# A decoder block on 8 cores: the full activations rounded in one ScalarE pass, their rests formed on VectorE in place of GpSimd

## The chip, the cores and the metric
The program runs on the 8 cores of one Trainium2 chip (two dies, cores 0 to 3 and 4 to 7). Each core computes 128 of the 1024 output tokens from its own inputs and exchanges nothing with the others. The metric is the device time in microseconds of the slowest core. Before the change it is 479.18 us, the median of three runs (478.94 to 483.75).

## The reference, cut to what matters
One block on x (1 x 1024 x 1024, float32):
```python
h = rmsnorm(x, norm1_g)                      # gain norm1_g per feature
aq, ak, av, gq, gk, gv, gr, glr, ga, gb = split(h @ w_in)
# attention: 3 groups (window, dilation) = (128,1), (512,4), (2048,16), 4 heads each,
# partial rotary embedding, banded softmax, the groups joined by their denominators
attn_out = dilated_attention_mixer(rope(aq), rope(ak), av)
# gated linear attention, chunks of 64, decay log_sigmoid(glr @ w_gate_lr + b) / 16
gla_out = rmsnorm(gla_chunked(gq, gk, gv, log_a), gla_norm_g) * silu(gr)
mix = sigmoid(ga) * (attn_out @ w_branch_a) + sigmoid(gb) * (gla_out @ w_branch_b)
x = x + mix @ w_out
g, u = split(rmsnorm(x, norm2_g) @ w_ffn_in)
x = x + (silu(g) * u) @ w_ffn_down
return rmsnorm(x, norm_f_g)
```

## The kernel before
**Arithmetic.** Every large product is taken in three parts. An operand a is split into hi, a rounded to the type fp32r, and lo, the rest a - hi, again in fp32r; the product is hi*hi + lo*hi + hi*lo on TensorE. Activations are used before normalisation: the per-token factor 1/rms multiplies results, and only the per-feature gain (norm1_g) is put into the operand.

**Weights.** They come as a stream of units of 128x1024 float32 (512 KB). `unit_plan` fixes the order: k1, gq, v1, q1, k2, q2, v2, q0, k0, v0 with four units each (numbers 0 to 39), then gk0 to gk3, and the rest. For each unit SyncE loads `raw` into a slot (L405) when TensorE is done with the unit that had the slot before. Then ScalarE rounds it to `whi` (L1021, `round_until`), VectorE subtracts to get `wlo` (L1376, `split_until`), and TensorE multiplies. There are 6 slots until the decayed scores are done and more after that. How far ahead each engine prepares is written out in its program: `ahead(name)` goes on to 3 units past the last of that name.

**Two sets of activations.** `h3_hi`/`h3_lo` are the 256 tokens that dilations 4 and 16 need (groups 1 and 2, and the own queries). `ht_hi`/`ht_lo` are all 1024 places, in 8 slabs of 128 features by 1024 tokens. They are used first by k0, then by the low-rank gate, v0 and gk0 to gk3. Each slab of x, transposed, is loaded to `xt_raw` (L420) between units 16 and 30.

**The full activations.** `round_all(c)` on ScalarE takes two passes of 128x1024: one multiplies `xt_raw` by the gain in place (L1055), one copies the product, rounded, to `ht_hi` (L1057). GpSimd waits for it and forms `ht_lo` (L454). TensorE's k0 waits before slab k for `ht_ready` k+1 (the counter that GpSimd raises). The calls stand between the other work of ScalarE: slab 0 after the second queries are copied, 1 after the first probabilities, 2 after unit 30, 3 after o_1, and 4 to 7 each behind a `square_row` (the sums of squares for 1/rms of all tokens; their rows come by `load_row` on ScalarE's own DMA queue).

**Around it on VectorE.** In program order: the rotation of the second queries and of k2 (`rotate_keys`, L1410 to L1422, with one split inside), splits to unit 34 (`ahead("v2")`, `ahead("q0")`), `mask_scores(2, 2, ...)` (L1429), `rotate_queries(0, 3)`, splits to unit 37, and then a wait for the root of the sums of squares. TensorE's k0 turns the last queries (`turn_last_queries`, L628) after slab 0, for which it needs `rotate_queries(0, 3)`; after slab 7 it spreads 1/rms (L637), on which the rotation of k0 and the softmax of group 0 depend.

Of the kernel before, what the change touches and what calls it, by code (L numbers as in the profile page):

```python
# [22 lines left out]
ALU = mybir.AluOpType  # L23
ACT = mybir.ActivationFunctionType
AX = mybir.AxisListType
F32 = mybir.dt.float32
# [7 lines left out]
KC = D // P  # L34
# [74 lines left out]
FIRST = {}  # L109
LAST = {}  # L110
# [47 lines left out]
def block_program(nc):  # L158
# [25 lines left out]
    with ExitStack() as ctx:  # L184
# [5 lines left out]
        def sem(name):  # L190
            return ctx.enter_context(nc.semaphore(name))
# [146 lines left out]
            sem(n) for n in ("squared3", "root3", "rstd3_ready", "diag3_ready", "rows3_done", "rstd3_ready_b"))  # L338
        h3_rounded, h3_ready = sem("h3_rounded"), sem("h3_ready")
        ht_rounded, ht_ready = sem("ht_rounded"), sem("ht_ready")  # L340
        ht_gained = sem("ht_gained")
        squared, root, rstd_ready, diag_ready, rows_done, rstd_ready_b = (
            sem(n) for n in ("squared", "root", "rstd_ready", "diag_ready", "rows_done", "rstd_ready_b"))
        gq_copied, gq_turned, gq_ready = sem("gq_copied"), sem("gq_turned"), sem("gq_ready")
# [92 lines left out]
        def _(pool):  # L437
# [9 lines left out]
            pool.dma_start(b_gate, bgate).then_inc(bias_loaded, 16)  # L447
            pool.wait_ge(bias_loaded, 16)
            pool.tensor_scalar(neg_b_gate, b_gate, -1.0, None, ALU.mult).then_inc(neg_bias_ready, 1)

            for c in range(KC):

                pool.wait_ge(ht_rounded, c + 1)
                pool.tensor_tensor(ht_lo[:, c, :], xt_raw[:, c, :], ht_hi[:, c, :].bitcast(F32), ALU.subtract)\  # L454
                    .then_inc(ht_ready, 1)

            pool.wait_ge(q_roped, 3)
            pool.dma_start(glr_raw[:, :, :], wglr).then_inc(glr_loaded, 16)
# [546 lines left out]
        def _(act):  # L1005
# [46 lines left out]
            def round_all(c):  # L1052

                act.wait_ge(xt_loaded[c], 16)
                act.activation(xt_raw[:, c, :], xt_raw[:, c, :], ACT.Copy, scale=gain1[:, c:c + 1]).then_inc(ht_gained, 1)  # L1055
                act.wait_ge(ht_gained, c + 1)
                act.activation(ht_hi[:, c, :], xt_raw[:, c, :], ACT.Copy).then_inc(ht_rounded, 1)  # L1057

            def query_rows(name, b, g):

# [297 lines left out]
        def _(dve):  # L1358
# [11 lines left out]
            def split_until(n):  # L1370

                while sent[0] <= min(n, UNITS - 1):
                    u = sent[0]
                    s = SLOT[u]
                    dve.wait_ge(rounded, u + 1)
                    dve.tensor_tensor(wlo[s][:, :], raw[s][:, :], whi[s][:, :].bitcast(F32), ALU.subtract)\  # L1376
                        .then_inc(split, 1)
                    sent[0] += 1

            def ahead(name, lead=AHEAD):  # L1380
                split_until(LAST[name] + lead)
# [9 lines left out]
            def rotate_queries(b, g):  # L1391
                dve.wait_ge(q_copied, g)
                src = bank(b).rearrange("p (h n) -> p h n", h=HEADS)
                half = ROPE // 2
                dve.scalar_tensor_tensor(q_cos[:, :, :], src[:, :, 0:ROPE], rstd_own,
                                         over(ropeq[:, 0, :], HEADS, ROPE), ALU.mult, ALU.mult)
                dve.scalar_tensor_tensor(q_rot[:, :, 0:half], src[:, :, half:ROPE], rstd_own,
                                         over(ropeq[:, 1, 0:half], HEADS, half), ALU.mult, ALU.mult)
                link(dve.scalar_tensor_tensor(q_rot[:, :, half:ROPE], src[:, :, 0:half], rstd_own,
                                              over(ropeq[:, 1, half:ROPE], HEADS, half), ALU.mult, ALU.mult))  # L1400
                follow()
                dve.tensor_tensor(q_tok[:, :, 0:ROPE], q_cos[:, :, :], q_rot[:, :, :], ALU.add).then_inc(q_roped, 1)

            swap = list(range(ROPE // 2, ROPE)) + list(range(ROPE // 2))

            def rotate_keys(name, first_bank, n, kt, width, per_token, rope, rot, after_sin=None, after_cos=None):

                group_done(dve, name)
                src = banks(first_bank, HEADS * width // HALF).rearrange("p (h n) -> p h n", h=HEADS)
                dve.tensor_tensor(kt[:, :, :], src, over(per_token, HEADS, width), ALU.mult).then_inc(k_read, 1)  # L1410
                dve.wait_ge(k_read, n)
                link(dve.stream_shuffle(rot[:, :, :], kt[0:ROPE, :, :], swap))
                follow()
                link(dve.tensor_tensor(rot[:, :, :], rot[:, :, :], over(rope[:, 1, :], HEADS, width, ROPE), ALU.mult))
                if after_sin is not None:
                    after_sin()
                link(dve.tensor_tensor(kt[0:ROPE, :, :], kt[0:ROPE, :, :], over(rope[:, 0, :], HEADS, width, ROPE),
                                       ALU.mult))
                if after_cos is not None:
                    after_cos()  # L1420
                follow()
                dve.tensor_tensor(kt[0:ROPE, :, :], kt[0:ROPE, :, :], rot[:, :, :], ALU.add).then_inc(k_ready, 1)  # L1422
# [41 lines left out]
            ahead("q2")  # L1464
            rotate_queries(0, 2)
            rotate_keys("k2", 2, 2, k12, SUB, rstd3_b[:, :], rope3, rot12, lambda: split_until(LAST["v2"]))
            ahead("v2")
            ahead("q0")

            mask_scores(2, 2, residue_scores(1), p12, mask12[:, 1, :], 2 * HEADS)  # L1470
            rotate_queries(0, 3)
            split_until(LAST["k0"] + 2)
            dve.wait_ge(root, 1)
            dve.reciprocal(rstd_tok, rstd_tok).then_inc(rstd_ready, 1)
# [426 lines left out]
```

## Time and profile before

| | us |
|---|---|
| median of three runs (lowest, highest) | 479.18 (478.94, 483.75) |
| profiled execution | 481.05 |
| its span on the slowest core (core 1) | 479.1 |
| spans of the other cores | 470.3 to 477.5 |
| busy: TensorE, VectorE, ScalarE, GpSimd | 440.7, 336.8, 311.8, 54.9 |

The span runs from the first to the last instruction of one core; the time of the execution has 1.95 us more. The page describes core 1. Busy times of different engines overlap, so a large share does not say by itself that an engine is the bound; what each engine waits for in a given stretch does.

### The profile page before, as it was taken

How to read it: one execution, taken by the hardware profiler on the slowest of the kernel's cores; microseconds unless marked ns; L12 is line 12 of the kernel's file. 1: busy time of each engine (PE TensorE's matmuls, PEld its weight loads, DVE VectorE, ACT ScalarE, POOL GpSimd, SP SyncE). 2: the span in 40 equal slices, each digit the busy share in tenths (PEclk: the TensorE clock that was granted, in tenths of full speed). 3: DMA queues.
4: the chain of work that ended last, by engine and by line, in shares of the span. 5: the costliest groups of instructions: out<-in, count | busy, mean ns of one | idle time of the engine just before them, and what ended most of it. 6: DMA issues, size and time to landing. Idle time of an engine off the chain costs nothing.

```text
span 479.1 us, 5791 instructions; the slowest of 8 cores (470.3 to 479.1 us)
## 1 busy us (share of the span) xinstructions
PE 440.7 (92%) x2216; PEld 369.4 (77%) x2216; DVE 336.8 (70%) x424; ACT 311.8 (65%) x429; POOL 54.9 (11%) x80
## 2 busy tenths in 40 slices
PE   2879897989999999999994999999999999999994
PEld 2858795879988778888883888888877678888882
DVE  2568557972049565857969757674499999989884
ACT  3474458968950666558677556564686797867773
POOL 3000001512610002132414100000000000000000
PEclk9979998999999999999889799999999999999999
DMA  6985999784641111121038569998899999999971
GB/s 192 270 306 162 284 310 302 238 299 133 201 135 48 46 45 49 46 71 47 0 89 273 178 188 301 347 354 285 254 312 319 321 319 317 333 337 319 323 284 44
DMA packets 29403, 103.99 MB, mean 217 GB/s; under 512 B 3616, under 2 KB 3744, under 8 KB 29376
## 3 DMA queue, kind: packets, MB, share of 16 engines
q1 hardware_dynamic: 27504, 97.66, 63.4%
q10 hardware_dynamic: 1152, 4.19, 2.7%
q0 software_dynamic: 720, 1.77, 1.2%
q8 instruction: 17, 0.28, 0.2%
q14 instruction: 10, 0.08, 0.1%
HBM read 103.09 MB, written 0.52 MB: 216 GB/s over the span
## 4 chain that ended last, share of the span: by engine, by line
PE 67%; DVE 16%; DMA 11%; ACT 4%; issue 1%; SPq 0%; DVEq 0%; ACTq 0%
PE ps L617 16%; DMA raw<-wstream 11%; DVE wlo L1376 8%; PE ps L571 7%; PE ps L573 7%; PE ps L572 7%; PE ps L899 6%; PE ps L594 3%; PE ps L596 3%; PE ps L595 3%; PE ps L912 2%; ACT whi L1021 2%; PE ps L628 2%; PE ps L988 2%; PE ps L990 2%; PE ps L989 2%
## 5 line engine op out<-in xcount | busy, mean ns | idle before, releaser
L1376 DVE TENSOR_TENSOR wlo<-raw,whi 128x1024 fp32r<-128x1024 f32 x170 | 205.9, 1250 | 59.0 <-ACT whi L1021 58.6
L1021 ACT ACTIVATE whi<-raw 128x1024 fp32r<-128x1024 f32 x170 | 171.0, 1054 | 47.8 <-DMA raw<-wstream 46.8
L571 PE MATMUL ps<-wlo,h_hi 128*128 128x512 f32 x168 | 69.7, 415 | 14.0 <-DVE wlo L1376 14.0
L572 PE MATMUL ps<-whi,h_hi 128*128 128x512 f32 x168 | 68.5, 408 | 0.0
L573 PE MATMUL ps<-whi,h_lo 128*128 128x512 f32 x168 | 68.4, 407 | 0.0
L571 PEld LDWEIGHTS ps<-wlo,h_hi 128*128 128x128 f32 x168 | 33.2, 198 | 23.9 <-DVE wlo L1376 16.7
L573 PEld LDWEIGHTS ps<-whi,h_lo 128*128 128x128 f32 x168 | 33.3, 198 | 7.4
L572 PEld LDWEIGHTS ps<-whi,h_hi 128*128 128x128 f32 x168 | 33.2, 198 | 6.5
L617 PE MATMUL ps<-ht_lo,whi 128*128 128x512 f32 (+3 forms) x128 | 36.6, 367 | 0.4 <-issue 0.4
L617 PE MATMUL ps<-ht_hi,whi 128*128 128x512 f32 (+3 forms) x128 | 35.8, 361 | 0.0
L617 PE MATMUL ps<-ht_hi,wlo 128*128 128x512 f32 (+3 forms) x128 | 35.6, 360 | 0.0
L454 POOL TENSOR_TENSOR ht_lo<-xt_raw,ht_hi 128x1024 fp32r<-128x1024 f32 x8 | 20.1, 2518 | 97.6 <-ACT ht_hi L1057 97.6
L617 PEld LDWEIGHTS ps<-ht_hi,whi 128*128 128x128 f32 x128 | 23.4, 193 | 3.4
L617 PEld LDWEIGHTS ps<-ht_hi,wlo 128*128 128x128 f32 x128 | 23.1, 191 | 3.4
L617 PEld LDWEIGHTS ps<-ht_lo,whi 128*128 128x128 f32 x128 | 22.4, 191 | 3.6 <-issue 0.8
L899 PE MATMUL ps<-at_lo,whi 128*128 128x512 f32 (+1 forms) x64 | 22.5, 352 | 0.5 <-ACT sig_a L1273 0.5
L899 PE MATMUL ps<-at_hi,wlo 128*128 128x512 f32 (+1 forms) x64 | 22.8, 356 | 0.0
L899 PE MATMUL ps<-at_hi,whi 128*128 128x512 f32 (+1 forms) x64 | 22.8, 356 | 0.0
L988 PE MATMUL ps<-wlo,hid_hi 128*128 128x512 f32 x44 | 18.2, 413 | 0.7 <-DVE hid_lo L1766 0.7
L990 PE MATMUL ps<-whi,hid_lo 128*128 128x512 f32 x44 | 17.3, 392 | 0.0
L989 PE MATMUL ps<-whi,hid_hi 128*128 128x512 f32 x44 | 17.2, 391 | 0.0
L594 PE MATMUL ps<-wlo,ht_hi 128*128 128x512 f32 x40 | 15.9, 399 | 0.0
(267 smaller groups left out, 821.5 us busy)
## 6 DMA issues: line engine op xcount, KB each, us to landing
raw<-wstream SPq DMA_DIRECT2D x162, 512.0 KB, 7.1
xt_raw<-xt SPq DMA_DIRECT2D x8, 512.0 KB, 8.6
x_all<-xtok ACTq DMA_DIRECT2D x8, 512.0 KB, 5.4
raw<-xblk SPq DMA_DIRECT2D x8, 512.0 KB, 10.1
x_raw<-x3t SPq DMA_DIRECT2D x4, 256.0 KB, 9.1
x_sub<-xtok SPq DMA_DIRECT2D x2, 512.0 KB, 16.2
x<-xtok SPq DMA_DIRECT2D x1, 512.0 KB, 12.7
gain_sb<-gain SPq DMA_DIRECT2D x1, 512.0 KB, 13.6
```

What stands on the lines that cost most here:

```text
L454: pool.tensor_tensor(ht_lo[:, c, :], xt_raw[:, c, :], ht_hi[:, c, :].bitcast(F32), ALU.subtract)\
L571: pe.matmul(dst, x_hi[:, k, :], w_lo[:, kk, :], start=first, stop=False)
L572: pe.matmul(dst, x_hi[:, k, :], w_hi[:, kk, :], start=False, stop=False)
L573: mm = pe.matmul(dst, x_lo[:, k, :], w_hi[:, kk, :], start=False, stop=last)
L594: pe.matmul(bank(b), x_hi(k, t), w_lo[:, kk, :], start=(k == 0), stop=False)
L617: mm = pe.matmul(flat[:, at:at + m], a[:, kk, cols], x(k, at - h * width, m), start=at // HALF not in opened, stop=(k == KC - 1 and a is w ...
L899: mm = pe.matmul(dst[:, :, q:P], a[:, t, :], s[:, t, :, q:P], start=(t == 0 and s is at_lo), stop=(t == KC - 1 and a is x_lo), skip_group_ ...
L988: pe.matmul(bank(4 + half), x_hi, w_lo[:, kk, :], start=first, stop=False)
L989: pe.matmul(bank(4 + half), x_hi, w_hi[:, kk, :], start=False, stop=False)
L990: mm = pe.matmul(bank(4 + half), x_lo, w_hi[:, kk, :], start=False, stop=last)
L1021: act.activation(whi[SLOT[u]][:, :], raw[SLOT[u]][:, :], ACT.Copy).then_inc(rounded, 1)
L1376: dve.tensor_tensor(wlo[s][:, :], raw[s][:, :], whi[s][:, :].bitcast(F32), ALU.subtract)\
```

## The change
`round_all(c)` has one ScalarE pass: `xt_raw` times the gain, written rounded to `ht_hi`. `xt_raw` is no longer overwritten. The subtraction on GpSimd is gone. In its place VectorE has `split_all(c)`, one scalar_tensor_tensor of 128x1024: `xt_raw` times the gain, minus `ht_hi`, into `ht_lo`. The eight calls are put into VectorE's program at fixed places. `ht_ready`, for which TensorE and GpSimd's DMA queue wait, is now raised by VectorE. The amount of arithmetic on TensorE and all loads are unchanged.

```diff
@@ semaphores
-        ht_gained = sem("ht_gained")
@@ gpsimd
-            for c in range(KC):
-
-                pool.wait_ge(ht_rounded, c + 1)
-                pool.tensor_tensor(ht_lo[:, c, :], xt_raw[:, c, :], ht_hi[:, c, :].bitcast(F32), ALU.subtract)\
-                    .then_inc(ht_ready, 1)
-
             pool.wait_ge(q_roped, 3)
             pool.dma_start(glr_raw[:, :, :], wglr).then_inc(glr_loaded, 16)
@@ scalar
             def round_all(c):
 
                 act.wait_ge(xt_loaded[c], 16)
-                act.activation(xt_raw[:, c, :], xt_raw[:, c, :], ACT.Copy, scale=gain1[:, c:c + 1]).then_inc(ht_gained, 1)
-                act.wait_ge(ht_gained, c + 1)
-                act.activation(ht_hi[:, c, :], xt_raw[:, c, :], ACT.Copy).then_inc(ht_rounded, 1)
+                act.activation(ht_hi[:, c, :], xt_raw[:, c, :], ACT.Copy, scale=gain1[:, c:c + 1]).then_inc(ht_rounded, 1)
@@ vector
+            def split_all(c):
+
+                dve.wait_ge(ht_rounded, c + 1)
+                dve.scalar_tensor_tensor(ht_lo[:, c, :], xt_raw[:, c, :], gain1[:, c:c + 1], ht_hi[:, c, :].bitcast(F32),
+                                         ALU.mult, ALU.subtract).then_inc(ht_ready, 1)
...
             rotate_keys("k2", 2, 2, k12, SUB, rstd3_b[:, :], rope3, rot12, lambda: split_until(LAST["v2"]))
+            split_all(0)
+            split_until(LAST["v2"] + 2)
+            split_all(1)
             ahead("v2")
+            split_all(2)
             ahead("q0")
+            split_all(3)
 
             mask_scores(2, 2, residue_scores(1), p12, mask12[:, 1, :], 2 * HEADS)
             rotate_queries(0, 3)
+            split_until(FIRST["k0"] + 3)
+            split_all(4)
+            split_all(5)
+            split_until(LAST["k0"] + 1)
+            split_all(6)
+            split_all(7)
             split_until(LAST["k0"] + 2)
```

VectorE, from the end of k2's rotation to the masking of the second residue scores. `wlo_71` and the like are the low halves in slots 4, 5, 0, 1, 2, 3, 4, thus units 28 to 34; the ISA rows are the masking. Before:

```order
L1422 TENSOR_TENSOR k_106<-k_106,rot_110 32x1024
L1376 TENSOR_TENSOR wlo_71<-raw_57,whi_85 128x1024
L1376 TENSOR_TENSOR wlo_72<-raw_58,whi_86 128x1024
L1376 TENSOR_TENSOR wlo_67<-raw_53,whi_81 128x1024
L1376 TENSOR_TENSOR wlo_68<-raw_54,whi_82 128x1024
L1376 TENSOR_TENSOR wlo_69<-raw_55,whi_83 128x1024
L1376 TENSOR_TENSOR wlo_70<-raw_56,whi_84 128x1024
L1376 TENSOR_TENSOR wlo_71<-raw_57,whi_85 128x1024
L1429 ISA p_108,stats<-ps,mask_150 128x256
```

VectorE at the same place in the changed kernel (its line numbers differ):

```order
L1419 TENSOR_TENSOR k_106<-k_106,rot_110 32x1024
L1398 SCALAR_TENSOR_TENSOR ht_lo<-xt_raw,vecs,ht_hi 128x1024
L1367 TENSOR_TENSOR wlo_71<-raw_57,whi_85 128x1024
L1367 TENSOR_TENSOR wlo_72<-raw_58,whi_86 128x1024
L1398 SCALAR_TENSOR_TENSOR ht_lo<-xt_raw,vecs,ht_hi 128x1024
L1367 TENSOR_TENSOR wlo_67<-raw_53,whi_81 128x1024
L1398 SCALAR_TENSOR_TENSOR ht_lo<-xt_raw,vecs,ht_hi 128x1024
L1367 TENSOR_TENSOR wlo_68<-raw_54,whi_82 128x1024
L1367 TENSOR_TENSOR wlo_69<-raw_55,whi_83 128x1024
L1367 TENSOR_TENSOR wlo_70<-raw_56,whi_84 128x1024
L1367 TENSOR_TENSOR wlo_71<-raw_57,whi_85 128x1024
L1398 SCALAR_TENSOR_TENSOR ht_lo<-xt_raw,vecs,ht_hi 128x1024
```

Four passes for `ht_lo` now stand between the rotation and the masking, the last of them between the split of unit 34 and the first masking instruction.

ScalarE, from the rounding of unit 30 to the rounding of unit 31, with slab 2 between them and its DMA issues for x_all. Before:

```order
L1021 ACTIVATE whi_81<-raw_53 128x1024 [waits loaded0]
L1055 ACTIVATE xt_raw<-xt_raw,vecs 128x1024 [waits xt_loaded2]
L1057 ACTIVATE ht_hi<-xt_raw 128x1024 [waits ht_gained]
L1042 DMA x_all_113<-xtok 128x1024 [waits k_ready]
L1042 DMA x_all_114<-xtok 128x1024 [waits k_ready]
L1021 ACTIVATE whi_82<-raw_54 128x1024 [waits loaded1]
```

ScalarE at the same place in the changed kernel:

```order
L1014 ACTIVATE whi_81<-raw_53 128x1024 [waits loaded0]
L1048 ACTIVATE ht_hi<-xt_raw,vecs 128x1024 [waits xt_loaded2]
L1035 DMA x_all_113<-xtok 128x1024 [waits k_ready]
L1035 DMA x_all_114<-xtok 128x1024 [waits k_ready]
L1014 ACTIVATE whi_82<-raw_54 128x1024 [waits loaded1]
```

One pass is gone ahead of the two loads; their own wait, for the rotated keys of k2, is the same.

## Rows read from the trace of the kernel before

**Rows 1.** The page: busy us, share of the span, instructions of each engine.
```profile
PE 440.7 (92%) x2216; PEld 369.4 (77%) x2216; DVE 336.8 (70%) x424; ACT 311.8 (65%) x429; POOL 54.9 (11%) x80
```
**Rows 2.** Spans and granted clock by core, cores 1 and 6.
```profile
core 1: 479.1 us, clock 0.973
...
core 6: 477.5 us, clock 0.974
```
**Rows 3.** Busy time by window, core 1: the stretch, its length, engines, PEclk, DMA share.
```profile
179.00:250.00 71.00, 71.00 (x376) 60.63 (x375) 50.32 (x95) 47.59 (x80) 17.93 (x41) 0.95 0.16 47
```
**Rows 4.** Chain of waits, core 1, ahead of the turn: start, us, what.
```profile
95.43 6.74 DMA raw<-wstream
102.20 1.07 ACT whi L1021
103.29 1.22 DVE wlo L1376
```
**Rows 5.** Timeline of TensorE, core 1: start, us, instruction, idle time before it.
```profile
76.67 0.50 PE L571 MATMUL ps<-wlo,h_hi 128*128 128x512 f32 x1 [3.22 <-DVE wlo L1376]
...
107.11 0.66 PE L628 MATMUL ps<-ident,q_tok 128*128 128x128 f32 x4 [1.41 <-DVE q_tok L1402]
```
**Rows 6.** Timeline, core 1: k0's slab 7 on TensorE, and GpSimd's last pass.
```profile
133.22 0.45 PE L617 MATMUL ps<-ht_lo,whi 128*128 128x512 f32 x2
...
128.85 2.39 POOL L454 TENSOR_TENSOR ht_lo<-xt_raw,ht_hi 128x1024 fp32r<-128x1024 f32 x1 [1.29 <-ACT ht_hi L1057]
```
**Rows 7.** Timeline of VectorE, core 6, 85 to 102 us.
```profile
85.22 3.43 DVE L1417 TENSOR_TENSOR k<-k,rope 32x1024 f32<-32x1024 f32 x1
...
89.82 12.45 DVE L1376 TENSOR_TENSOR wlo<-raw,whi 128x1024 fp32r<-128x1024 f32 x7
```
**Rows 8.** Timeline of TensorE, core 6: its waits from 76 to 112 us.
```profile
91.08 0.50 PE L571 MATMUL ps<-wlo,h_hi 128*128 128x512 f32 x1 [0.92 <-DVE wlo L1376]
94.42 0.50 PE L571 MATMUL ps<-wlo,h_hi 128*128 128x512 f32 x1 [1.68 <-DVE wlo L1376]
104.86 0.66 PE L628 MATMUL ps<-ident,q_tok 128*128 128x128 f32 x4 [0.50 <-DVE q_tok L1402]
```
**Rows 9.** Timeline of GpSimd, core 6: its second pass.
```profile
84.66 2.91 POOL L454 TENSOR_TENSOR ht_lo<-xt_raw,ht_hi 128x1024 fp32r<-128x1024 f32 x1 [1.58 <-ACT ht_hi L1057]
```
**Rows 10.** Timeline of VectorE, core 1: k2's last addition, splits 28 to 31, 35 to 37.
```profile
87.47 3.32 DVE L1422 TENSOR_TENSOR k<-k,rot 32x1024 f32<-32x1024 f32 x1
90.72 6.80 DVE L1376 TENSOR_TENSOR wlo<-raw,whi 128x1024 fp32r<-128x1024 f32 x4
...
109.67 3.50 DVE L1376 TENSOR_TENSOR wlo<-raw,whi 128x1024 fp32r<-128x1024 f32 x3 [2.61 <-ACT whi L1021]
```
**Rows 11.** Core 1: one line's instructions (ns min/median/max), and a group (busy, mean ns).
```profile
L1055 ACT ACTIVATE xt_raw<-xt_raw,vecs x8: 1137/1151/1160, 79.4 to 126.5; 128x1024 f32<-128x1024 f32 x8
...
L1563 DVE SCALAR_TENSOR_TENSOR log_a<-log_a,soft 128x1024 f32<-128x1024 f32 x4 | 4.9, 1220 | 6.3 <-ACT soft L1185 6.3
```
**Rows 12.** Timeline of ScalarE's DMA queue, core 1: the first two rows of x_all.
```profile
91.30 0.87 ACTq L1042 DMA_DIRECT2D x_all<-xtok  x2
```
**Rows 13.** Busy time by window, core 1, columns as in rows 3 (PEclk and DMA share last).
```profile
77.00:80.00 3.00, 3.00 (x10) 2.36 (x9) 3.00 (x4) 2.50 (x4) 0.00 (x0) 0.62 1.03 330
80.00:83.00 3.00, 3.00 (x15) 2.39 (x14) 2.92 (x8) 2.54 (x3) 1.30 (x1) 0.81 0.87 279
...
90.00:91.00 1.00, 1.00 (x6) 0.80 (x6) 1.00 (x2) 1.00 (x2) 0.00 (x0) 1.00 0.06 25
```
**Rows 14.** Timeline of ScalarE, core 6: the rounding of unit 34.
```profile
98.78 1.06 ACT L1021 ACTIVATE whi<-raw 128x1024 fp32r<-128x1024 f32 x1 [1.22 <-DMA raw<-wstream]
```

## The prediction, made before the changed kernel was run
> **What bounds the kernel now.** I read the page's busy shares first. TensorE is busy for 440.7 us, 92% of the span, VectorE 70%, ScalarE 65%, GpSimd 11% [rows 1]. TensorE's operands, though, reach it through VectorE, so the question is local: in the stretch that the change touches, who is waited for last? The spans by core come next, since the time is that of the slowest: core 1 with 479.1, core 6 with 477.5 [rows 2]. Third comes whether a delay there survives to the end. From 179 to 250 us TensorE is busy for all of the 71 us and the DMA engines work at a share of 0.16 [rows 3]: with six weight slots nothing is fetched ahead, and later slots open only when TensorE and VectorE reach the decayed scores. So a microsecond won or lost near 100 us goes through to the end nearly one to one.
>
> The place is the turn of the group-0 queries (TensorE L628). TensorE does it after slab 0 of k0, and VectorE must first finish its splits, mask the residue scores and rotate those queries. On core 1 the chain of waits reads: weight unit 34 (the third of k0) is released by TensorE at 95.43 and lands 6.74 us later; ScalarE rounds it at 102.20, VectorE splits it at 103.29, and the turn comes at 107.11 [rows 4], after 1.41 us of idle time of TensorE [rows 5]. From there TensorE runs without a gap through k0 (slab 7 starts at 133.22, [rows 6]).
>
> Core 6 is another picture, and cores 0, 2, 3, 4 and 7 look like it. VectorE does its seven splits before the masking in one run of 12.45 us [rows 7], 1.78 us each, where core 1's undisturbed split of unit 34 shows 1.22 [rows 4]. TensorE waits for such splits at 91.08 and 94.42, for 0.92 and 1.68 us, and for the turn 0.50 us [rows 8]. The reason stands in the GpSimd row: from 84.66 to 87.57 GpSimd forms one slab of ht_lo [rows 9], and a rotation of VectorE from 85.22 takes 3.43 us [rows 7]. On core 1 the closing addition of the rotation takes 3.32 us [rows 10]. A VectorE operation that falls into a GpSimd pass loses 2.2 us.
>
> **The change, part by part.**
> ScalarE: eight passes of L1055 go, 1.151 us each [rows 11], 9.2 us in all. What is left takes the 1.15 of the scaled form. Four of them stand before the turn, 4.6 us. They free nothing by themselves on core 1, where ScalarE waits for the landing. They do pull forward what ScalarE issues: x_all's first two loads, at 91.30 on core 1 [rows 12], come right behind a removed pass (the gains of the two before it end in waits for TensorE's transposes), so I count one pass, 1.15 us. The DMA share just before, from 90 to 91, is 0.06 [rows 13]: the early loads fall into an empty stretch and are out of the way of units 33 and 34 up to 1.15 us earlier. Bounds of what unit 34 gains: 0 (other transfers set its landing) and 1.15. I take 0.7.
>
> GpSimd: eight passes go, 2.4 us or a little more each, 19 to 20 in all. None is waited for now: the last starts at 128.85 and TensorE wants it at 133.22 [rows 6]. What they give back is VectorE's lost time. Four passes fall into VectorE's dense stretch. On core 6 the gain is 3.43 - 1.22 = 2.2 in the rotation and 12.45 - 7 x 1.15 = 4.4 in the splits, together 6.6. (1.15 is what one of an undisturbed run takes: three splits in 3.50 us, the last with its full 1.21, [rows 10].) On core 1 it is 2.1 in the rotation, 6.80 - 4 x 1.15 = 2.2 in the splits [rows 10], and more in the one after them, which does not count since VectorE then waits for a landing.
>
> VectorE: eight scalar_tensor_tensor of 128x1024 come in. The same form with other tiles takes 1.220 us (L1563, [rows 11]), 1.15 in a run; a scalar read from a tile may add a little, and I bound it by 1.15 and 1.30. Four stand before the turn: +4.6 us. The last of the four stands **directly between the split of unit 34 and the masking**, so it lies wholly behind the landing. The other four stand in stretches where VectorE waits for whole microseconds. Their own wait is for ScalarE's rounding of slabs 4 to 7, which now comes 1.15 to 4.6 us earlier; behind them in line are the splits of units 36 and 37, which TensorE wants only in v0, after all of k0. Slab 7, rounded now at 128.85, is so at 124.3 or a little later and split by 126; it is wanted at 133.22. Cost nothing; were ScalarE's rounding to come over 7 us later than that, it would show.
>
> GpSimd's queue: its DMA for glr_raw now waits only for the query rotation and goes out some 20 us sooner, the constants for k0 some 5 us. In the chain of waits neither was the last to come anywhere. Nothing.
>
> **The sum.** Core 6: VectorE's run of work until unit 34 is split shortens by 6.6 and lengthens by 3 x 1.15 = 3.45, so work alone would put the end of that split 3.2 us earlier. But unit 34 lands at 98.78 [rows 14], and landing, rounding and split need 98.78 + 1.06 + 1.2 = 101.05, against 102.2 now: 1.15 earlier. The fourth pass takes these 1.15 back: 0 with the landing where it is. The landing moves, however. TensorE's 0.92 us wait before unit 28 vanishes, so the slot is released that much earlier, and the x_all loads are out of the way. Of 0.92 + 0.7, VectorE's own queue admits perhaps 0.9 to 1.2. **Core 6: -0.9**, from 0 to -1.5. Core 1: TensorE does not wait before unit 28, so +1.2 for the fourth pass less 0.7: **+0.5**, from 0 to +1.3.
>
> The profiled execution took 481.05 us, with a span of 479.1 on core 1 and 1.95 around it. Its sum is 481.05 + 0.5 = 481.5. The median of the runs is 479.18; less the same 1.95 its slowest core has a span near 477.2, which is that of core 6 and not the late core 1. So I take the sign of core 6, with half a microsecond of core 1 mixed in where it is the slowest: 479.18 - 0.5 = **478.7 us**.
>
> **Rivals.**
> *The fourth pass decides* (slower). All cores look like core 1: the landing of unit 34 does not move, and split_all(3) adds its whole length in front of the masking. For it: core 5 shows core 1's pattern as well, and core 1 is the slowest of the execution profiled. Against it: six cores have a saturated VectorE. It decides as soon as unit 34 lands no earlier on the slowest core. Time: 479.18 + 1.2 = 480.4. Chance 0.28.
> *The waits of TensorE all vanish* (faster). On core 6 they are 0.92 + 1.68 + 0.50 = 3.1 us [rows 8]. It needs unit 34 some 3 us earlier, which its slot (released by unit 28, itself held by one of the waits) half allows. 479.18 - 3.1 = 476.1. Chance 0.11.
> *The clock falls.* On core 1 TensorE's idle time before the turn grows from 1.41 to 2.1 to 2.7 us. After an idle time of 3.22 us [rows 5] the granted clock was 0.62 from 77 to 80 and 0.81 from 80 to 83 [rows 13], that is, for much of the time 1.2 GHz: 3 x 0.38 + 3 x 0.19 = 1.7 us lost. After 1.41 us nothing fell. Time 479.18 + 1.2 + 1.7 = 482.1. Chance 0.05. The Trainium skill ("TensorE: Matmul & The Clock Gate", section on HAM oscillation) says that waits between dense stretches put the array back to half rate; this core's fall after 3.22 us agrees.
> *VectorE is simply overloaded.* If the long operations have another cause than GpSimd (or the new ones are lengthened too), core 6 gets 4 x 1.15 = 4.6 us in a run that has no gap: 479.18 + 4.6 = 483.8. Against it: every 3.4 us operation overlaps a GpSimd pass. Chance 0.03. The Trainium skill ("Perfetto Trace Analysis", "Optimizing Scalar/DVE Operations") advises to move work off a saturated VectorE, to GpSimd at need, which speaks against this change; it adds that the two share a read port, so that such a move may not help. The 3.4 us operations under GpSimd's passes bear out the second half.
> My own case has 0.50; 0.03 is left for the unknown.
>
> **Numbers.** The forecast's own range is 477.7 to 479.3. With the fourth-pass case and its bounds, and part of the case of vanished waits, the range is 476.8 to 480.9. It leaves out about 0.2. About 1% (4.8 us) is what a measurement of this kernel can tell from no change; no case but the unknown and the overload reaches it: faster 0.04, same 0.93, slower 0.03.
>
> **What would show it.** No VectorE operation of 128x1024 over 1.4 us between 76 and 105 us; GpSimd near 35 us busy; ScalarE near 302; VectorE within 3 us of 337 (+9.8 for the passes, -9 for the lost time). On cores like 6, TensorE's waits for units 28 and 29 gone and the wait before the turn 1 to 2 us; on core 1 that wait longer than 1.41 by 0.5 on average. The new passes at 1.15 to 1.3 us. Wrong would be: a wait of TensorE for ht_lo in k0; a landing of unit 34 later than before; k0's slab 1 starting over 1.5 us earlier; or a half-rate stretch after the turn.

## The result and the profile after: slower by half a per cent

| | before | changed |
|---|---|---|
| median of 21 runs each, us | 479.81 | 483.37 |
| ratio, 95% interval | | 1.005 (1.0029 to 1.007) |
| span of the profiled execution, slowest core, us | 479.1 (core 1) | 481.4 (core 0) |

In some executions of either kernel the cores of one die or of both run at a lower granted clock and the time is some per cent longer; the ratio leaves these out, the medians don't, so the ratio is what counts. It says 2.4 us lost, where 0.5 us of gain was forecast, and 483.37 lies outside the range given. The loss is under the 1% that the prediction set as the least to be told from no change; that it is a loss rests on the interval, which leaves 1 out, and on the repeat below. The page of the changed kernel describes core 0. First its engines, in the columns of [rows 1]:

```profile
PE 442.9 (92%) x2216; PEld 371.9 (77%) x2216; DVE 340.2 (71%) x432; ACT 303.0 (63%) x421; POOL 34.9 (7%) x72
```

ScalarE lost 8.8 us of work, GpSimd 20.0, VectorE gained 3.4 net, much as counted beforehand. The groups that the change touches (page, the costliest groups: busy, mean ns, idle before):

```profile
L1367 DVE TENSOR_TENSOR wlo<-raw,whi 128x1024 fp32r<-128x1024 f32 x170 | 202.3, 1229 | 59.6 <-ACT whi L1014 59.1
L1398 DVE SCALAR_TENSOR_TENSOR ht_lo<-xt_raw,vecs,ht_hi 128x1024 fp32r<-128x1024 f32 x8 | 10.2, 1277 | 8.6 <-ACT ht_hi L1048 8.6
L1048 ACT ACTIVATE ht_hi<-xt_raw,vecs 128x1024 fp32r<-128x1024 f32 x8 | 9.2, 1148 | 1.6 <-ACT x_all L1040 1.6
```

Spans by core, where [rows 2] stood:

```profile
core 0: 481.4 us, clock 0.966
core 1: 473.7 us, clock 0.975
core 2: 477.0 us, clock 0.977
...
core 6: 467.5 us, clock 0.978
```

**The chain of waits on core 0** is the answer to [rows 4]. It starts where TensorE releases the slot for unit 34 and runs to the end of k0's slab 1:

```profile
93.92 5.81 DMA raw<-wstream
...
99.75 1.07 ACT whi L1014
...
100.84 1.22 DVE wlo L1367
102.07 1.20 DVE ht_lo L1398
...
105.86 0.66 PE ps L621 x4
106.52 5.37 PE ps L610 x24
```

The landing of unit 34 still releases everything, and the new pass (102.07) has a link of its own in the chain. Behind the turn, slab 1's 24 matmuls take 5.37 us. In the chain of core 1 of the kernel before they take 3.81:

```profile
107.77 3.81 PE ps L617 x24
```

The timelines of TensorE on cores 0, 1 and 6 and of VectorE on core 0 tell why and how it came to that:

```profile
105.86 0.66 PE L621 MATMUL ps<-ident,q_tok 128*128 128x128 f32 x4 [2.35 <-DVE q_tok L1393]
101.26 0.93 PE L621 MATMUL ps<-ident,q_tok 128*128 128x128 f32 x4 [2.49 <-DVE q_tok L1393]
95.95 0.66 PE L621 MATMUL ps<-ident,q_tok 128*128 128x128 f32 x4 [0.98 <-DVE q_tok L1393]
```

```profile
85.55 1.21 DVE L1419 TENSOR_TENSOR k<-k,rot 32x1024 f32<-32x1024 f32 x1
...
98.02 1.23 DVE L1367 TENSOR_TENSOR wlo<-raw,whi 128x1024 fp32r<-128x1024 f32 x1 [0.41 <-ACT whi L1014]
100.84 1.22 DVE L1367 TENSOR_TENSOR wlo<-raw,whi 128x1024 fp32r<-128x1024 f32 x1 [1.60 <-ACT whi L1014]
101.99 1.28 DVE L1398 SCALAR_TENSOR_TENSOR ht_lo<-xt_raw,vecs,ht_hi 128x1024 fp32r<-128x1024 f32 x1
```

The 3.4 us operations of [rows 7] and [rows 10] are gone: the rotation's last addition takes 1.21. But VectorE now idles for 1.60 us before the split of unit 34, and ScalarE before it 1.76, for the landing. Windows of core 0, columns as in [rows 3]:

```profile
86.00:96.00 10.00, 10.00 (x54) 8.55 (x53) 8.89 (x8) 8.20 (x10) 0.00 (x0) 1.00 0.85 272
96.00:104.00 8.00, 7.51 (x41) 6.46 (x39) 5.61 (x9) 3.04 (x4) 0.00 (x0) 1.00 0.94 310
106.00:112.00 6.00, 6.00 (x31) 5.66 (x31) 1.23 (x1) 5.59 (x11) 0.61 (x1) 0.72 0.03 11
```

Up to the landing the DMA engines are busy for most of the time (0.85, 0.94). After the turn the granted clock is 0.72: for part of the six microseconds TensorE ran at 1.2 GHz in place of 2.4. On core 6, idle for 0.98, it stayed at 1.00 from 96 to 102 us.

**One measure for every kernel below.** Let the stage run from TensorE's start on unit 23, the last of q2 (the first row of [rows 5]; the texts put on record before the runs call it unit 22), to its spread of 1/rms after slab 7. The time from there to the end is the same on average in the two kernels (342.1 us before, 342.0 and 342.1 in two executions of the changed one), and 341.4 to 343.2 in the others. Means over the eight cores of one profiled execution each; "rounding" is the start of ScalarE's pass on unit 34, "turn" the start of TensorE's turn of the last queries, both counted from the stage's start; "clock" counts cores whose piece from turn to spread took 31.4 to 32.8 us in place of 29.9 (26.8 where the turn comes a slab later, and no core over 27.3):

| kernel | rounding | turn | clock | stage (longest) | ratio |
|---|---|---|---|---|---|
| before | 24.8 | 30.1 | 0 | 60.0 (60.8) | 1 |
| changed | 23.4 | 29.5 | 3 | 60.0 (62.2) | 1.005 |
| changed, again | 24.5 | 30.6 | 5 | 61.8 (64.4) | 1.0043 |
| fourth pass behind the rotation of the queries | 24.4 | 29.3 | 2 | 59.8 (64.7) | 0.9967 |
| before, no GpSimd passes | 25.9 | 30.8 | 7 | 62.6 (64.2) | 1.0028 |
| before, one more pass | 25.1 | 31.7 | 5 | 62.6 (63.9) | 1.0037 |
| changed, turn after slab 1 | 23.3 | (later) | 0 | 58.4 (59.4) | 0.996 |
| before, rows late | 23.1 | 30.4 | 0 | 60.3 (62.5) | 0.9997 |
| changed, rows late | 22.7 | 29.1 | 0 | 59.0 (61.0) | 0.9959 |
| the same, again | 21.6 | 28.4 | 0 | 58.3 (60.0) | 0.9928 |
| all three edits | 21.8 | (later) | 0 | 58.6 (59.5) | 0.9984 |
| rows late, fourth behind | 21.7 | 28.2 | 0 | 58.1 (59.8) | 0.9922 |
| before, no GpSimd, rows late | 23.2 | 28.3 | 0 | 58.2 (59.8) | 0.9931 |
| changed, ScalarE's two passes kept | 24.7 | 30.8 | 5 | 61.9 (65.2) | 1.0032 |

Stage and ratio go together in the main: in the repeat of the changed kernel +1.8 us on the mean core stands beside +0.43%, 2.1 us. The longest stage matters as well as the mean: in each of the six executions of the table in which a clock fell, the slowest core is one of those whose clock had fallen. A single profile can be off by one or two microseconds, as the two of the changed kernel show, so it is the ratios that decide.

### The profile page after: what moved, and what is told of

Same layout as the page of the kernel before. It is cut to its first block, busy times and chain, and to the rows that moved or that the text cites. A ratio compares the mean times of both kernels' runs of the same rounds, so it can differ in the third digit from the quotient of the medians.

```text
span 481.4 us, 5783 instructions; the slowest of 8 cores (467.5 to 481.4 us)
## 1 busy us (share of the span) xinstructions
PE 442.9 (92%) x2216; PEld 371.9 (77%) x2216; DVE 340.2 (71%) x432; ACT 303.0 (63%) x421; POOL 34.9 (7%) x72
## 4 chain that ended last, share of the span: by engine, by line
PE 64%; DVE 18%; DMA 11%; ACT 4%; issue 1%; POOL 1%; SPq 0%; DVEq 0%; ACTq 0%; POOLq 0%
PE ps L610 16%; DMA raw<-wstream 11%; DVE wlo L1367 9%; PE ps L564 6%; PE ps L565 6%; PE ps L566 6%; PE ps L892 6%; PE ps L589 3%; PE ps L587 3%; PE ps L588 3%; PE ps L905 2%; ACT whi L1014 2%; PE ps L621 2%; PE ps L981 2%; PE ps L983 2%; PE ps L982 2%
## 5 line engine op out<-in xcount | busy, mean ns | idle before, releaser
L1367 DVE TENSOR_TENSOR wlo<-raw,whi 128x1024 fp32r<-128x1024 f32 x170 | 202.3, 1229 | 59.6 <-ACT whi L1014 59.1
L610 PE MATMUL ps<-ht_lo,whi 128*128 128x512 f32 (+3 forms) x128 | 37.9, 379 | 0.0
L610 PE MATMUL ps<-ht_hi,whi 128*128 128x512 f32 (+3 forms) x128 | 37.1, 372 | 0.0
L610 PE MATMUL ps<-ht_hi,wlo 128*128 128x512 f32 (+3 forms) x128 | 36.7, 369 | 0.0
L610 PEld LDWEIGHTS ps<-ht_hi,whi 128*128 128x128 f32 x128 | 24.4, 201 | 3.6
L610 PEld LDWEIGHTS ps<-ht_lo,whi 128*128 128x128 f32 x128 | 23.3, 198 | 3.0
L1275 ACT ACTIVATE ah_hi<-ps,vecs 128x512 fp32r<-128x512 f32 x8 | 5.5, 683 | 20.2 <-PE ps L892 20.2
L1689 DVE SCALAR_TENSOR_TENSOR ah_lo<-ps,vecs,ah_hi 128x512 fp32r<-128x512 f32 x8 | 6.0, 750 | 15.6 <-ACT ah_hi L1275 15.6
```

The source lines that it names most:

```text
L610: mm = pe.matmul(flat[:, at:at + m], a[:, kk, cols], x(k, at - h * width, m), start=at // HALF not in opened, stop=(k == KC - 1 and a is w ...
```

## The experiments

Ratios are to the kernel before, measured on the same chip beside each run. Each of the three groups of runs below had a chip of its own.

### First group: which part of the change costs

**The fourth pass out of the way.** In the changed kernel `split_all(3)` moves behind the rotation of the last queries:

```diff
-            split_all(3)
 
             mask_scores(2, 2, residue_scores(1), p12, mask12[:, 1, :], 2 * HEADS)
             rotate_queries(0, 3)
+            split_all(3)
```

> The changed kernel with one call moved: split_all(3) stands behind the masking and the query rotation and no longer between the split of unit 34 and the masking. Theory (the fourth pass lengthens TensorE's idle time before the turn, and its clock falls when that time is about 2.4 us or more): idle time before the turn at most 1.4 us on every core, from the turn to the spread of 1/rms 29.9 us on all eight cores in place of 31.4 on three, ratio to before 0.996 to 1.000. Rival (the loss lies elsewhere, in the landing of unit 34 or behind the spread): the ratio stays 1.003 to 1.007.

Ratio 0.9967 (0.9938 to 0.9997), against 1.005 and 1.0043 with the pass in front. The pass costs about 0.8% where it stands, 4 us, with intervals of 0.2 to 0.4% on each ratio and the three runs on different chips: more than its 1.2 us. Part of that is the clock, fallen on 2 cores here against 3 and 5; no run parts the rest. The step on idle time missed partly: cores 1 and 2 wait 2.2 and 2.0 us, and core 7 waits 3.65 since its unit 34 is late, as ScalarE's timeline of core 7 shows:

```profile
100.22 1.06 ACT L1014 ACTIVATE whi<-raw 128x1024 fp32r<-128x1024 f32 x1 [3.00 <-DMA raw<-wstream]
```

**The relief alone.** The kernel before without GpSimd's eight subtractions. Its `ht_lo` is zero, set once near the start (from 12.97 to 20.19 us on core 2), so the kernel leaves the low part of these products out; the matmuls are as many as before:

```diff
@@ gpsimd
+            for c in range(KC):
+                pool.memset(ht_lo[:, c, :].bitcast(F32), 0.0).then_inc(lo_cleared, 1)
+            pool.wait_ge(lo_cleared, KC)
...
             for c in range(KC):
 
                 pool.wait_ge(ht_rounded, c + 1)
-                pool.tensor_tensor(ht_lo[:, c, :], xt_raw[:, c, :], ht_hi[:, c, :].bitcast(F32), ALU.subtract)\
+                pool.memset(ht_lo[:, c, 0:1].bitcast(F32), 0.0)\
                     .then_inc(ht_ready, 1)
```

> The kernel before, with the eight subtractions of GpSimd left out (ht_lo is zero, set once at the start, so the third part of the products with ht is missing). It is the relief of VectorE alone, without new work for it. Theory (VectorE loses 2.2 us in each operation that meets a GpSimd pass, and is what TensorE waits for on most cores): no VectorE operation over 1.4 us at 76 to 105 us, from TensorE's start on unit 22 to the turn 28.3 to 29.5 us in place of 28.8 to 30.8, ratio 0.996 to 0.999. Rival (the landing of unit 34 sets the turn anyway): 1.000 within 0.001, with the long operations gone all the same.

Ratio 1.0028 (0.9998 to 1.0059): taking contention away from VectorE, with nothing put in its place, gains nothing and probably loses. That lies above what was expected and above its rival, though the interval reaches the rival's 1.000. This is the run that speaks most plainly. Core 2, first ScalarE, then VectorE, then TensorE, then a window from the turn on:

```profile
100.59 1.06 ACT L1025 ACTIVATE whi<-raw 128x1024 fp32r<-128x1024 f32 x1 [3.47 <-DMA raw<-wstream]
```
```profile
87.31 3.48 DVE L1380 TENSOR_TENSOR wlo<-raw,whi 128x1024 fp32r<-128x1024 f32 x3
...
101.68 1.23 DVE L1380 TENSOR_TENSOR wlo<-raw,whi 128x1024 fp32r<-128x1024 f32 x1 [3.12 <-ACT whi L1025]
```
```profile
105.51 1.11 PE L632 MATMUL ps<-ident,q_tok 128*128 128x128 f32 x4 [3.93 <-DVE q_tok L1406]
```
```profile
105.00:110.00 5.00, 4.49 (x17) 4.20 (x18) 2.19 (x4) 4.94 (x13) 0.00 (x0) 0.50 0.03 14
```

Three splits in 3.48 us: VectorE is free of the slowdown. It then idles 3.12 us for unit 34, TensorE 3.93 us at the turn, and TensorE ran at its lower level afterwards (0.50 is 1.2 GHz all through). The clock fell on seven of eight cores. The chain of waits on core 2 shows why unit 34 is late:

```profile
91.27 9.29 DMA raw<-wstream
```

The load of unit 34 takes 9.29 us, where [rows 4] has 6.74. On the mean of the eight cores TensorE does release the slot earlier, 17.4 us into the stage in place of 18.1; but the load then takes 8.5 us in place of 6.7, and unit 34 lands 1.1 us later. What that load shares the DMA engines with is tested in the second group.

**The cost alone.** The kernel before with one more scalar_tensor_tensor of 128x1024 in front of the masking, into a spare tile:

```diff
@@ vector
             ahead("q0")
+            dve.wait_ge(ht_rounded, 4)
+            dve.scalar_tensor_tensor(at_spare[:, :], xt_raw[:, 3, :], gain1[:, 3:4], ht_hi[:, 3, :].bitcast(F32),
+                                     ALU.mult, ALU.subtract).then_inc(spare_done, 1)
             mask_scores(2, 2, residue_scores(1), p12, mask12[:, 1, :], 2 * HEADS)
```

> The kernel before with one more VectorE pass of 128x1024 into a spare tile, directly ahead of the masking: the cost of the place alone. Theory: the turn comes 1.2 us later on every core, the idle time before it 1.7 to 2.8 us, and on cores where it is 2.35 or more the stretch from the turn to the spread takes 31.4 us in place of 29.9; ratio 1.003 to 1.006. Rival without a fall of the clock: all cores at 29.9, ratio 1.002 to 1.003.

Ratio 1.0037 (1.0009 to 1.0066), 1.8 us. The turn comes 1.7 us later on the mean core, and the clock fell on five. It fell on core 4 after an idle time of 1.71 us and not on core 0 after 3.04:

```profile
106.38 0.84 PE L630 MATMUL ps<-ident,q_tok 128*128 128x128 f32 x4 [1.71 <-DVE q_tok L1404]
...
104.03 0.66 PE L630 MATMUL ps<-ident,q_tok 128*128 128x128 f32 x4 [3.04 <-DVE q_tok L1404]
```

Core 3 in the chain of waits, the turn and slab 1:

```profile
105.74 1.12 PE ps L630 x4
106.86 4.86 PE ps L619 x24
```

**The turn later.** In the changed kernel k0 turns the last queries after slab 1, and two other pieces move on by a slab:

```diff
-                 features_ready=ht_ready, after={0: turn_last_queries, 1: second_probs, 3: second_output, 7: spread_rstd})
+                 features_ready=ht_ready, after={1: turn_last_queries, 2: second_probs, 4: second_output, 7: spread_rstd})
```

> The changed kernel, with TensorE turning the last queries behind slab 1 of k0 instead of slab 0 (and the two steps after it one slab later): 3.8 us of products stand in front of the wait. Theory: no idle time before the turn, no fall of the clock, from the start on unit 22 to the spread 57.5 to 59 us on all cores in place of 58.4 to 62.2; ratio to before 0.993 to 0.998. Rival (the wait comes back in front of unit 33 or the second probabilities): an idle time of over 1 us there, ratio 1.000 or more.

Ratio 0.996 (0.9933 to 0.9986). With 3.8 us of matmuls put in front of the waited-for turn, no core idles there over 0.19 us and no clock falls. So with that wait gone the whole loss is gone. (The edit moves two other pieces too, and nothing here parts their share.) On every core a small new wait shows up at slab 4, 0.56 to 0.85 us, for a slab that VectorE splits late; on core 3:

```profile
115.78 0.53 PE L610 MATMUL ps<-ht_lo,whi 128*128 128x512 f32 x2 [0.56 <-DVE ht_lo L1398]
```

### Second group: what delays unit 34

**Rows late, in both kernels.** The first two loads of x_all, 512 KB each, leave ScalarE's queue while SyncE's queue fetches the units up to 34. They move behind the rounding of unit 34 (their squares are wanted much later):

```diff
-            load_row(0)
-            load_row(1)
             round_until(LAST["q0"])
...
             query_rows("q0", 0, 3)
+            load_row(0)
+            load_row(1)
             load_row(2)
```

> The kernel before with ScalarE's first two x_all loads (1 MB) issued behind the rounding of unit 34, not ahead of unit 31's. Theory (the stretch is bound by the landing of unit 34, and the x_all loads share the DMA engines with units 33 and 34): the rounding of unit 34 starts 21.5 to 23.5 us behind TensorE's start on unit 22 in place of 23.5 to 25.7. VectorE, slowed by GpSimd, then becomes what the turn waits for, so the turn comes only 0 to 1 us sooner; ratio 0.997 to 1.000. Rival (the landing does not depend on the x_all loads): landing and ratio as before, 1.000; if the late rows hold up the squares and so the spread of 1/rms: above 1.002.

> The changed kernel with the same move of the two x_all loads. Theory: unit 34 lands at 21.5 to 23 us behind the start on unit 22 on all eight cores, none late; idle time before the turn at most 1.5 us (the fourth pass is still ahead of the masking), no fall of the clock, ratio to before 0.995 to 0.999. Rival (the fourth pass alone makes the loss): idle times over 2.3 us on some cores and 1.003 to 1.006 as for the change itself.

Before, rows late: 0.9997 (0.9958 to 1.0035). Changed, rows late: 0.9959 (0.9916 to 1.0002). The rounding of unit 34 starts 1.7 us earlier in the first and 0.6 to 1.8 us earlier in the second than with the rows early. The load of unit 34 itself takes 3.7 and 4.4 us on the mean core, in place of 6.7 before and of 5.8 and 7.2 in the two executions of the changed kernel. One part of what was expected failed: on core 0 of the changed kernel unit 34 is still rounded 25.0 us into the stage, and TensorE idles 1.82 us at the turn, though its clock stayed. In the kernel before, no core's ScalarE waits for that landing any more; there VectorE takes its place as the bound. Core 1, VectorE's timeline:

```profile
81.66 3.42 DVE L1417 TENSOR_TENSOR k<-k,rope 32x1024 f32<-32x1024 f32 x1
...
86.26 6.81 DVE L1376 TENSOR_TENSOR wlo<-raw,whi 128x1024 fp32r<-128x1024 f32 x4
93.40 5.30 DVE L1376 TENSOR_TENSOR wlo<-raw,whi 128x1024 fp32r<-128x1024 f32 x3 [0.33 <-ACT whi L1021]
```

and of GpSimd there:

```profile
81.27 2.73 POOL L454 TENSOR_TENSOR ht_lo<-xt_raw,ht_hi 128x1024 fp32r<-128x1024 f32 x1 [1.75 <-ACT ht_hi L1057]
86.86 2.86 POOL L454 TENSOR_TENSOR ht_lo<-xt_raw,ht_hi 128x1024 fp32r<-128x1024 f32 x1 [2.86 <-ACT ht_hi L1057]
92.49 2.85 POOL L454 TENSOR_TENSOR ht_lo<-xt_raw,ht_hi 128x1024 fp32r<-128x1024 f32 x1 [2.77 <-ACT ht_hi L1057]
```

Each of the three passes of GpSimd lies under a VectorE row that is 1.9 to 2.2 us too long: 3.42 in place of 1.21, 6.81 in place of 4 x 1.15, 5.30 in place of 3 x 1.15. The Trainium skill ("SBUF — State Buffer", section "Who interferes with whom") calls the port pair that the two engines share an exclusive lock; this trace agrees, with those 1.9 to 2.2 us for each pass of 2.7 to 2.9.

**All three edits** (fourth pass behind, rows late, turn after slab 1):

```diff
-                 features_ready=ht_ready, after={0: turn_last_queries, 1: second_probs, 3: second_output, 7: spread_rstd})
+                 features_ready=ht_ready, after={1: turn_last_queries, 2: second_probs, 4: second_output, 7: spread_rstd})
...
-            load_row(0)
-            load_row(1)
...
-            split_all(3)
```

> The changed kernel with all three moves: split_all(3) behind the query rotation, the two x_all loads behind the rounding of unit 34, the turn behind slab 1 of k0. Theory: TensorE runs without idle time from unit 22 to the spread on every core, 57 to 58.5 us, ratio 0.992 to 0.996. Rival (another wait, for unit 33 or for the probabilities, takes the place): 0.996 to 1.000.

A miss: 0.9984 (0.9952 to 1.0016), no better than one edit alone. The wait for the low half of slab 4 is there again, 0.56 to 0.57 us on all eight cores; it comes with the later turn, which has nothing left to hide here. Without the later turn (below) the stage is 58.1 in place of 58.6. The stage would have allowed more than was measured, but the interval overlaps with those of the single edits and of the pair below, so whether anything more was given back is not shown.

**The changed kernel once more**, with no edit:

> The changed kernel again, beside the others on this chip. If its loss is its own: ratio 1.003 to 1.007, with two to four of eight cores idle for over 2.3 us before the turn and 31.4 us from the turn to the spread. If it was the draw of those executions: 1.000 within 0.002.

1.0043 (1.0006 to 1.008): the loss is there on another chip too. It also showed that the length of the idle time doesn't decide alone what the clock does. Core 7 waits 1.80 us and falls; core 4 waits 2.66 and does not. TensorE's turn and the window behind it, core 7, then core 4:

```profile
103.59 1.06 PE L621 MATMUL ps<-ident,q_tok 128*128 128x128 f32 x4 [1.80 <-DVE q_tok L1393]
...
103.50:110.00 6.50, 6.41 (x33) 5.96 (x34) 1.27 (x2) 6.08 (x13) 0.61 (x1) 0.74 0.05 16
```
```profile
105.19 0.66 PE L621 MATMUL ps<-ident,q_tok 128*128 128x128 f32 x4 [2.66 <-DVE q_tok L1393]
...
105.00:111.00 6.00, 5.81 (x40) 5.44 (x41) 1.36 (x2) 5.65 (x12) 0.61 (x1) 1.00 0.04 11
```

### Third group: both brakes off

**Rows late and the fourth pass behind**, in the changed kernel:

```diff
-            load_row(0)
-            load_row(1)
...
+            load_row(0)
+            load_row(1)
             load_row(2)
...
-            split_all(3)
...
             rotate_queries(0, 3)
+            split_all(3)
```

> The changed kernel with two moves: the x_all loads behind the rounding of unit 34, and split_all(3) behind the query rotation. Theory: the turn 27.2 to 28.5 us behind the start on unit 22, idle time before it under 0.7 us, no fall of the clock, ratio 0.993 to 0.997. Rival (nothing left to gain at this place, since the end is set by other variation): as the late loads alone, 0.996.

0.9922 (0.9883 to 0.9962), 478.36 us against 482.68 beside it: faster than both kernels. No core idles at the turn, none loses its clock. On core 7, the chain of waits through the turn:

```profile
97.55 3.82 PE ps L610 x24
101.37 0.44 PE ps L621 x4
101.81 3.81 PE ps L610 x24
```

TensorE goes from slab 0 into the turn and on into slab 1 with nothing between.

**The same two brakes off from the other side.** The kernel before, without GpSimd's subtractions (the edit shown above) and with rows late:

```diff
-                pool.tensor_tensor(ht_lo[:, c, :], xt_raw[:, c, :], ht_hi[:, c, :].bitcast(F32), ALU.subtract)\
+                pool.memset(ht_lo[:, c, 0:1].bitcast(F32), 0.0)\
...
-            load_row(0)
-            load_row(1)
...
+            load_row(0)
+            load_row(1)
             load_row(2)
```

> The kernel before without GpSimd's eight subtractions (ht_lo is zero, so the third part of the products with ht is missing) and with the x_all loads behind unit 34's rounding. Theory (VectorE's relief is worth nothing where the landing of unit 34 ends the wait, and something where it does not): unit 34's rounding at 21.5 to 23.5 us behind the start on unit 22, turn at 27.5 to 28.7, ratio 0.993 to 0.997, where the relief alone made the kernel slower. Rival (the relief hurts in another way, as by TensorE asking for weights sooner): 1.000 or more.

0.9931 (0.9896 to 0.9966). The relief alone gave 1.0028, the late rows alone 0.9997, both together 0.9931. Neither gains without the other, as with two waits side by side of which the longer one counts. `ht_lo` is zero here too and no clock falls, so the zeros are not what made it fall with the relief alone. On core 2, requested at the same 91.27 us as with the relief alone, the load of unit 34 takes 5.74 us in place of 9.29:

```profile
91.27 5.74 DMA raw<-wstream
```

**ScalarE's part.** The changed kernel with ScalarE's two passes kept and a plain subtraction on VectorE:

```diff
@@ scalar
-                act.activation(ht_hi[:, c, :], xt_raw[:, c, :], ACT.Copy, scale=gain1[:, c:c + 1]).then_inc(ht_rounded, 1)
+                act.activation(xt_raw[:, c, :], xt_raw[:, c, :], ACT.Copy, scale=gain1[:, c:c + 1]).then_inc(ht_gained, 1)
+                act.wait_ge(ht_gained, c + 1)
+                act.activation(ht_hi[:, c, :], xt_raw[:, c, :], ACT.Copy).then_inc(ht_rounded, 1)
...
-                dve.scalar_tensor_tensor(ht_lo[:, c, :], xt_raw[:, c, :], gain1[:, c:c + 1], ht_hi[:, c, :].bitcast(F32),
-                                         ALU.mult, ALU.subtract).then_inc(ht_ready, 1)
+                dve.tensor_tensor(ht_lo[:, c, :], xt_raw[:, c, :], ht_hi[:, c, :].bitcast(F32), ALU.subtract)\
+                    .then_inc(ht_ready, 1)
```

> The changed kernel with ScalarE's two passes kept and only the subtraction moved to VectorE: it tells the ScalarE half of the change. Theory (ScalarE's saved passes count only through the time at which x_all is requested): x_all is requested at 13.5 to 16 us behind the start on unit 22 in place of 11.6 to 14.8, so it runs into units 33 and 34, unit 34's rounding starts at 24.5 to 26.5, idle time before the turn over 2.3 us on most cores, ratio 1.005 to 1.009. Rival (the landing is not affected): as the change, 1.003 to 1.006.

1.0032 (1.0006 to 1.0059), below what was expected, and not to be told from the changed kernel: halving ScalarE's work neither helped nor hurt by an amount seen here.

**Changed, rows late, again:**

> The changed kernel with late x_all loads once more, to narrow its ratio. Theory: 0.994 to 0.998 again. Rival: 1.000, the first result was a draw.

0.9928 (0.99 to 0.9957), beside 0.9922 with the fourth pass behind as well. So once the rows are late, where the fourth pass stands can't be told from these runs; the run before it of the same kernel had 0.9959, with an interval that reaches 1.

## Why the prediction was wrong

**The step that failed** is the sum of core 6, the sentences "The landing moves, however" to "Core 6: -0.9", and the choice of core 6 as the picture of most cores. Its VectorE was indeed busy without a gap, and VectorE did hold the last link on six of eight cores. But the landing was close behind: [rows 14] already had ScalarE waiting 1.22 us for unit 34, and on all eight cores of the kernel before the wait ahead of that rounding, 1.05 to 2.19 us, ends with the DMA. The prediction's own arithmetic gave "0 with the landing where it is", so everything hung on the landing, and that was credited with TensorE's vanished wait (0.92) and the earlier rows (0.7). The first of the two is what the relief alone tests: the slot is released 0.7 us earlier there, but the load takes 1.8 us longer, and the rounding starts 1.1 us later in the stage, not earlier. An earlier request was taken for an earlier landing. In the changed kernel, with both terms, the landing came 1.5 us earlier in one execution and 0.3 in the other, and the fourth pass behind it, 1.20 to 1.28 us, is a certain cost; so the turn stood at 29.5 and 30.6 where it had stood at 30.1. What turned this small difference into a loss, as far as the runs show it, is the clock, below.

In the first profiled execution cores 3 to 6 did gain, with stages of 58.3 to 58.7 against 60.1 to 60.8: unit 34 was rounded 2.5 to 3.0 us earlier there. Cores 0, 1, 2 and 7 lost 0.8 to 3.4, and in the repeat seven cores lost 0.5 to 4.3 and one 0.2. A gain on half of the cores is worth nothing to a time that the slowest sets. Nor was there one core to stand for the slowest: the prediction took core 6 for it because its span of one execution matched the median, but in the 21 executions of the changed kernel each of the eight cores was the slowest at least once.

**The x_all term** (0.7, bounds 0 and 1.15) was the smaller half of what there was to see. The request moved by more than the one pass counted: 15.0 us into the stage before, 14.4 with the relief and ScalarE's two passes, 12.1 and 13.0 with one. The rounding of unit 34 stood at 24.8, 24.7, and 23.4 and 24.5. So halving ScalarE's work is worth 0.2 to 1.4 us of landing, near the bounds given, and a gain that the ratios (1.0032 against 1.0043 and 1.005) don't resolve. What was overlooked is that the two loads cost far more by being ahead of unit 34 at all. They are 1 MB, at the 272 to 310 GB/s of the windows above some 3.6 us of transfer; issued behind it, they let it be rounded 0.6 to 2.9 us sooner in four pairs of kernels, and its load takes 3.7 to 4.6 us on the mean core in place of 5.8 to 8.5. The Trainium skill ("DMA: Bandwidth & Descriptors", section "Issuing engines are not separate DMA queues") says that transfers run on the same 16 engines and interleave, whichever engine issued them. The runs agree: ScalarE's loads held up one of SyncE's.

**The clock** got a chance of 0.05 because I made it need 2.1 to 2.7 us of idle time, which I placed on core 1 alone, and had one stall of 3.22 us to go by. It happened on three and five of eight cores, for 1.5 to 2.9 us each. The prediction priced "The fourth pass decides" (0.28) and this rival together, 1.2 plus 1.7 us, at 482.1 us; that is near what came, though the landing did move, which the first of the two excludes. The time is that of the slowest of eight cores, and in both profiled executions of the changed kernel the slowest was a core whose clock had fallen; the chance had to be that of the worst core, not that of one.

**What held.** The relief: no VectorE operation of 128x1024 over 1.3 us between 76 and 105 us, and TensorE's waits for units 28 and 29 are gone on all eight cores. The passes: 1.277 us on average, inside 1.15 to 1.30. GpSimd 34.9 us busy (35), ScalarE 303.0 (302), VectorE 340.2 (337, 3.2 over where 3 were allowed). No wait for `ht_ready` in k0. A delay near 100 us does go through to the end: the time behind the stage stays at 342 us. That core 1 gets worse by the fourth pass was right too (idle for 2.49 us where it had been 1.41).

**Its own signs of being wrong.** Three of the four came. The half-rate stretch after the turn is one. On cores 3 to 6 of the first execution the turn, with slab 1 right behind it, came 1.6 to 2.4 us earlier in the stage, a larger gain than was forecast. And on core 0 unit 34 was rounded later in both executions (24.6 and 24.4 us into the stage, 23.5 before).

**Still open.** Which idle times make the clock fall, what the fourth pass costs beyond its own length and the clock, and whether the three edits together gave back more than their 0.56 us wait.

## What to carry to other kernels

A saturated engine is the bound only if the last wait of the chain ends with it: look, core by core, at what releases the instruction that closes the chain, here ScalarE's rounding and its 1 to 2 us of waiting for a DMA. A load that is requested earlier need not land earlier: look at what else is on the DMA engines. Two brakes side by side have to be taken off together (1.0028 and 0.9997 alone, 0.9931 both), and a prefetch that nobody needs soon should not be issued ahead of a load that is waited for, on whichever queue. And work that is moved off a side engine must not be put between the last arrival and the wait it feeds.

## What the runs showed of the hardware

- A TensorE idle time of 1.80 us was followed by a fall of the granted clock, one of 2.66 us in the same execution was not; in another execution it was 1.71 and 3.04 us. A fall cost 1.5 to 2.9 us.
- A VectorE operation of 128x1024, or 32x1024, with two operands in SBUF lost 1.9 to 2.2 us when a GpSimd subtraction of 128x1024 fell upon it, and GpSimd's pass, 2.4 us alone, took up to 3.2 us as well.
- The same load of 512 KB took 6.7 us (mean of eight cores) with 1 MB requested on another queue 3.1 us ahead of it, 8.5 us with 2.0 us ahead, 5.8 and 7.2 us with 5.5 and 4.3 us ahead, and 3.7 to 4.6 us in five kernels with that 1 MB behind it.
- scalar_tensor_tensor with a scalar per partition read from a tile took 1.28 us for 128x1024, a plain subtraction of that size 1.21 to 1.23.
